# Reordering the first mixers of a two-block transformer kernel

### Which function is being tuned?

```
h = rms_norm(x, attn_norm)
q_da, k_da, v_da, rw_cols, q_mem = split(h @ w_in)        # 512, 512, 512, 1024, 256 columns
# differential attention: 4 heads x 2 maps of 64
q = rms_norm(q_da) * 64 ** -0.5 ; k = rms_norm(k_da)
p = softmax(causal(q @ k.T + alibi)) ; o = (p[:, 0] - lam * p[:, 1]) @ v
o_da = rms_norm(o, sub_gain) * (1 - lam_init)
# RWKV-7: 4 heads of 64, one step for each token
cols = cols + (prev_token(cols) - cols) * mu              # r, k, v, xw, xa, xg
w = -softplus(-(w0 + tanh(xw) @ w2)) - 0.5 ; a = sigmoid(a0 + xa @ a2) ; g = sigmoid(xg) @ g2
kk = normalize(k * k_k) ; k = k * (1 + (a - 1) * k_a) ; decay = exp(-exp(w))
state = state * decay + (state @ -kk) (kk * a)^T + v k^T ; y = state @ r
o_rw = (group_norm(y) + sum(r * k * r_k) * v) * g
# memory attention: 4 heads of 64 over 256 memory rows
mk, mv = split(rms_norm(mem) @ w_mem_kv) ; o_mem = softmax(norm(q_mem) @ norm(mk).T / 8) @ mv
x = x + concat(o_da, o_rw, o_mem) @ w_out
x = x + experts(rms_norm(x), 16 experts, 2 of one group for each token)
```

### Which lines change?

- The inputs are fetched in another order: the tokens in two pieces, a small piece of the constants, the weight `rw1`, and then the rest. The norm of the tokens goes by tile.
- The projections are cut into halves and stand in a new order; `mem_kv` comes last of them, its second half beside level 2, and `rw1` comes before `rw0`.
- TI and TT aren't set to the identity and then taken through level 0. Both are written directly: TT as the identity less the masked A, TI as the identity less its transpose, by TensorE.
- Differential attention goes beside levels 1 to 5, two steps a level, and the memory attention beside level 6 and the chain R, SA, state, Y. Its softmax has buffers of its own.
- The output sums of three of four banks begin with blocks 0 to 3 before the recurrence's norm is done, then come 6 and 7, and 4 and 5 at the end. The first fetches of expert weights that need room in the mixers' memory wait for the second memory bank to be read, where they waited for the first output sum.
- VectorE, ScalarE and GpSimd have their work in the new order; some copies went from VectorE to ScalarE (`o_da`) and so did the eviction of `memT`.

The core of the diff: the weights' order, TensorE's program, VectorE's level loop, and the fetches.

```diff
@@ -148,7 +150,7 @@
 
 
 
-MIX1_LOADS = ["rw0", "rw1", "q_mem", "mem_kv", "q_da", "k_da", "v_da", "out0", "out1"]
+MIX1_LOADS = ["rw1", "rw0", "q_mem", "q_da", "k_da", "v_da", "mem_kv", "out0", "out1"]
 SPLIT2 = (["vg", "kv", "q", "rec", "xd", "gate", "v", "u"]
           + [f"mg{n}{half}" for n in (3, 1, 0, 2) for half in range(2)] + ["out0_2", "out1_2"])
 MIX2_LOADS = (["vg", "kv", "q", "cmp0", "rec", "cmp1", "xd", "gate", "v", "u"]
...
-            e.wait_ge(got_consts, 16)
-            e.wait_ge(normed.sem, normed.at("x"))
-            turn_rows("hT", hn, KD)
-            e.wait_ge(bank[("hT", 6)].free, bank[("hT", 6)].turn)
-            project_channels("rw0", hT)
+            def memory_step(n):
+
+                if n < 4:
+                    memory_scores(n)
+                if 0 < n < 5:
+                    memory_turn(n - 1)
+                if n > 1:
+                    memory_values(n - 2)
+
+            def da_step(n):
+                if n < 8:
+                    da_scores(n)
+                if 0 < n < 9:
+                    da_turn(n - 1)
+                if n > 1:
+                    da_values(n - 2)
+
+            def gram(name):
+                _, left, right, _ = GRAMS[name]
+                fills = [claim(("gram", name, half)) for half in range(2)]
+                for c in range(4):
+                    for half in range(2):
+                        rr = H64[half]
+                        t = e.matmul(fills[half].ap[:, c * P:(c + 1) * P], left[rr, c, :], right[rr, c, :], start=True,
+                                     stop=True)
+                        if c == 3:
+                            t.then_inc(fills[half].full, 1)
+
+            e.wait_ge(got_first, 16)
+            for i in range(NT):
+                e.wait_ge(normed.sem, normed.at(f"x{i}"))
+                for h in range(2):
+                    f = claim(("hT", i, h))
+                    for d in range(4):
+                        t = e.transpose(f.ap[:, d * P:(d + 1) * P], hn[:, i, (4 * h + d) * P:(4 * h + d + 1) * P], ident)
+                    t.then_inc(f.full, 1)
+            project_channels("rw1", hT, 0, turned="hT")
+            project_channels("rw1", hT, 2)
             e.wait_ge(normed.sem, normed.at("mem"))
             turn_rows("memT", mem, KD)
-            project_channels("rw1", hT)
-            project_tokens("q_mem", hT, 256, 256)
+            project_channels("rw0", hT, 0)
 
             e.wait_ge(got_params, 16)
+            e.wait_ge(got_consts, 16)
             e.wait_ge(ra.sem, ra.at("lora"))
             e.wait_ge(rv.sem, rv.at("sg"))
...
                 if c:
                     tgt.then_inc(fg.full, 1)
-            e.wait_ge(bank[("memT", 6)].free, bank[("memT", 6)].turn)
-            project_tokens("mem_kv", memT)
+            project_channels("rw0", hT, 2)
+            project_tokens("q_mem", hT, 0, 256)
+            project_tokens("q_mem", hT, 1, 256)
             e.wait_ge(ra.sem, ra.at("kk_square"))
             f = claim("kk2")
-            e.matmul(f.ap, PM("pair"), tmp.rearrange("p c s -> p (c s)"), start=True, stop=True).then_inc(f.full, 1)
-            e.wait_ge(normed.sem, normed.at("q_mem"))
-            turn_rows("qmT", q_mem, 2)
-            project_tokens("q_da", hT)
+            e.matmul(f.ap, PM("pair"), n2f, start=True, stop=True).then_inc(f.full, 1)
+            project_tokens("q_da", hT, 0)
             e.wait_ge(rv.sem, rv.at("bonus_in"))
             f = claim("bonus")
             e.matmul(f.ap, PM("pair"), tmp.rearrange("p c s -> p (c s)"), start=True, stop=True).then_inc(f.full, 1)
-            e.wait_ge(normed.sem, normed.at("mk"))
...
-            e.wait_ge(bank[("mkT", 0)].free, bank[("mkT", 0)].turn)
-            e.wait_ge(bank[("qmT", 0)].free, bank[("qmT", 0)].turn)
-            memory_scores(0)
-            e.wait_ge(normed.sem, normed.at("q_da"))
-            turn_rows("qT", q_da, 4)
-            project_tokens("k_da", hT)
-            memory_turn(0)
-            memory_scores(1)
-            e.wait_ge(normed.sem, normed.at("k_da"))
-            turn_rows("kT", k_da, 4)
-            memory_values(0)
-            project_tokens("v_da", hT)
-            memory_turn(1)
-            memory_scores(2)
+            project_tokens("q_da", hT, 1)
+            e.wait_ge(normed.sem, normed.at("q_mem"))
+            turn_rows("qmT", q_mem, 2)
+            project_tokens("k_da", hT, 0)
             f = claim("vT")
             for c in range(2):
...
-            memory_turn(2)
-            memory_scores(3)
-            for gi, (dst, left, right, mask) in enumerate(GRAMS):
-                fills = [claim(("gram", gi, half)) for half in range(2)]
+            project_tokens("k_da", hT, 1)
+            e.wait_ge(normed.sem, normed.at("q_da"))
+            turn_rows("qT", q_da, 4)
+            gram("C")
+            gram("D")
+            project_tokens("v_da", hT, 0)
+            e.wait_ge(normed.sem, normed.at("k_da"))
+            turn_rows("kT", k_da, 4)
...
-                        rr = H64[half]
-                        t = e.matmul(fills[half].ap[:, c * P:(c + 1) * P], left[rr, c, :], right[rr, c, :], start=True,
-                                     stop=True)
-                        if c == 3:
-                            t.then_inc(fills[half].full, 1)
-            memory_values(2)
-            memory_turn(3)
-            e.wait_ge(bank[("qT", 2)].free, bank[("qT", 2)].turn)
+                    t = e.transpose(f.ap[:, c * P:(c + 1) * P], level[half][:, c, :], ident)
+                t.then_inc(f.full, 1)
+            gram("B")
             e.wait_ge(bank[("kT", 2)].free, bank[("kT", 2)].turn)
-            da_scores(0)
-            memory_values(3)
-            e.wait_ge(ra.sem, ra.at("T_start"))
-            e.wait_ge(rv.sem, rv.at("T_start"))
-            e.wait_ge(bank[("v_da", 1)].free, bank[("v_da", 1)].turn)
-
-
-            for lv in range(7):
+            da_step(0)
+            e.wait_ge(bank[("memT", 6)].free, bank[("memT", 6)].turn)
+            project_tokens("mem_kv", memT, 0)
+
+            def beside(lv, part):
+
+                if lv < 6:
+                    if (lv, part) == (2, 1):
+                        project_tokens("mem_kv", memT, 1)
+                    else:
+                        da_step(2 * lv + part - (1 if lv < 3 else 2))
+                else:
+                    memory_step(part)
+                if (lv, part) == (4, 1):
+                    e.wait_ge(normed.sem, normed.at("mk"))
+                    turn_rows("mkT", mk, 2)
+                if (lv, part) == (5, 1):
+                    for key in ("mkT", "qmT"):
+                        e.wait_ge(bank[(key, 0)].free, bank[(key, 0)].turn)
+
+            for lv in range(1, 7):
                 for half in range(2):
                     e.wait_ge(masked.sem, masked.at(f"{lv}{half}"))
-                    if lv:
-                        e.wait_ge(bank[("TT", lv - 1, half)].free, bank[("TT", lv - 1, half)].turn)
+                    done = bank[("TT", lv - 1, half) if lv > 1 else ("X", 0, half)]
+                    e.wait_ge(done.free, done.turn)
                     f = claim(("X", lv, half))
                     blk = level[half + 2 * (lv % 2)]
                     for c in range(4):
                         t = e.matmul(f.ap[:, c * P:(c + 1) * P], blk[:, c, :], TI[:, half, c, :], start=True, stop=True)
                     t.then_inc(f.full, 1)
-                da_scores(lv + 1)
-                if lv:
-                    da_values(lv - 1)
+                beside(lv, 0)
+                if lv == 1:
+                    e.wait_ge(rv.sem, rv.at("T_first"))
                 for half in range(2):
                     x = bank[("X", lv, half)]
                     e.wait_ge(x.free, x.turn)
@@ -867,14 +916,13 @@
                     for c in range(4):
                         t = e.matmul(f.ap[:, c * P:(c + 1) * P], X[:, half, c, :], TT[:, half, c, :], start=True, stop=True)
                     t.then_inc(f.full, 1)
-                da_turn(lv)
-            da_values(6)
-
-
-            e.wait_ge(bank["bkT"].free, bank["bkT"].turn)
-            for kx in range(2):
-                if kx:
-                    e.wait_ge(bank["state"].free, bank["state"].turn)
+                beside(lv, 1)
+
+
+            for key in ("bkT", ("gram", "B", 1), ("gram", "D", 1)):
+                e.wait_ge(bank[key].free, bank[key].turn)
+
+            def first_product(kx):
                 f = claim(("R", kx))
                 for pair in range(2):
                     c = 2 * pair + kx
...
-                e.wait_ge(f.free, f.turn)
-                for half in range(2):
-                    if kx == 0:
-                        e.wait_ge(bank[("TT", 6, half)].free, bank[("TT", 6, half)].turn)
+
+            def solved(kx):
+                r = bank[("R", kx)]
+                e.wait_ge(r.free, r.turn)
                 f = claim(("SA", kx))
                 for pair in range(2):
```

(158 more changed lines are left out.)

501 lines of the change are left out of this document (261 added, 240 removed).

### What did one profiled run look like?

How to read it: one execution, slowest core, us unless ns; L and a number is a source line. 1 busy time by engine, 2 the same in 40 slices (tenths; PEclk the granted TensorE clock), 3 DMA queues, 4 the chain that set the end, 5 groups by cost and what they waited for, 6 DMA issues and landing times.

```text
span 1072.9 us, 12397 instructions
## 1 busy us (share of the span) xinstructions
PE 973.6 (91%) x5084; PEld 568.1 (53%) x5084; DVE 456.8 (43%) x992; ACT 239.2 (22%) x460; POOL 42.3 (4%) x38
## 2 busy tenths in 40 slices
PE   5997789949899999997998989979999899999995
PEld 4843368834543333333988776656767443333332
DVE  4345258532522222224658747754345522222223
ACT  2122133200100000002544446513142100000001
POOL 1011123010000000000000000000000000000000
PEclk9998889959899999998999999989999899999998
DMA  8432220007799999997473224324557899999993
GB/s 343 161 154 78 79 79 2 1 1 313 311 429 429 428 428 427 427 428 319 158 280 130 101 88 149 118 79 157 195 195 314 347 431 428 427 427 428 427 428 165
DMA packets 20910, 276.44 MB, mean 258 GB/s; under 512 B 2416, under 2 KB 2544, under 8 KB 3696
## 3 DMA queue, kind: packets, MB, share of 16 engines
q1 hardware_dynamic: 20560, 273.54, 62.3%
q10 hardware_dynamic: 288, 2.02, 0.4%
HBM read 274.51 MB, written 1.05 MB: 257 GB/s over the span
## 4 chain that ended last, share of the span: by engine, by line
PE 78%; DVE 9%; DMA 7%; ACT 2%; issue 2%; POOL 1%; POOLq 0%; SPq 0%; DVEq 0%; ACTq 0%
PE bank L1056 19%; PE bank L1072 9%; PE bank L617 7%; PE bank L1246 5%; PE bank L654 4%; PE bank L655 3%; PE bank L656 3%; PE bank L629 3%; DMA weight_ring<-in_w_dn 3%; DMA more_slots<-in_w_dn 3%; PE bank L1027 2%; PE bank L1092 2%; PE bank L1029 2%; PE bank L852 2%; DVE mixers L1761 1%
## 5 line engine op out<-in xcount | busy, mean ns | idle before, releaser
L1056 PE MATMUL bank<-more_slots,experts 128*64 128x512 f32 x592 | 134.3, 597 | 0.2
L1761 DVE TENSOR_TENSOR weight_rest<-weight_ring,w_hi 128x1024 fp32r<-128x1024 f32 (+1 forms) x72 | 83.8, 1193 | 66.4 <-ACT w_hi L1594 66.2
L1056 PE MATMUL bank<-weight_ring,experts 128*64 128x512 f32 x432 | 98.6, 598 | 0.5 <-DVE experts L1761 0.5
L1761 DVE TENSOR_TENSOR resid<-resid,bank 128x512 f32<-128x512 f32 x72 | 48.3, 683 | 91.2 <-PE bank L1093 66.7
L1594 ACT ACTIVATE w_hi<-weight_ring 128x1024 fp32r<-128x1024 f32 (+1 forms) x72 | 71.6, 1031 | 48.6 <-DMA weight_ring<-in_w_in 18.2
L617 PE MATMUL bank<-weight_ring,mixers 128*128 128x512 f32 (+1 forms) x192 | 79.7, 575 | 2.9 <-DVE mixers L1761 2.9
L1056 PEld LDWEIGHTS bank<-more_slots,experts 128*64 128x64 f32 x592 | 40.1, 137 | 73.5 <-issue 72.3
L1761 DVE TENSOR_TENSOR experts<-bank,consts 128x512 f32<-128x512 f32 x40 | 27.3, 691 | 121.0 <-PE bank L1029 118.0
L1548 ACT ACTIVATE yg_hi<-bank 128x512 fp32r<-128x512 f32 x32 | 18.8, 594 | 265.0 <-PE bank L1072 265.0
L654 PE MATMUL bank<-w_hi,x_lo 128*128 128x512 f32 (+1 forms) x176 | 71.7, 408 | 6.5 <-issue 5.8
L655 PE MATMUL bank<-w_hi,x_hi 128*128 128x512 f32 (+1 forms) x176 | 69.5, 395 | 0.0
(11 more groups left out here) (303 smaller groups left out, 1401.2 us busy)
## 6 DMA issues: line engine op xcount, KB each, us to landing
more_slots<-in_w_gu SPq DMA_DIRECT2D x37, 2048.0 KB, 18.3
weight_ring<-in_w_gu SPq DMA_DIRECT2D x27, 2048.0 KB, 16.7
more_slots<-in_w_dn SPq DMA_DIRECT2D x17, 2048.0 KB, 19.2
weight_ring<-in_w_dn SPq DMA_DIRECT2D x15, 2048.0 KB, 22.1
weight_ring<-in_w_mg SPq DMA_DIRECT2D x8, 2048.0 KB, 7.9
weight_ring<-in_w_in SPq DMA_DIRECT2D x6, 2048.0 KB, 8.8
weight_ring<-in_w_in_a SPq DMA_DIRECT2D x5, 2048.0 KB, 8.0
weight_ring<-in_w_out SPq DMA_DIRECT2D x4, 2048.0 KB, 7.7
```

The costliest lines, as they stand in the source:

```text
L1056: t = e.matmul(f.ap[H64[y], :], xg[:, 4 * h + d, 64 * y:64 * y + 64], w[:, y, d, :], start=h == 0 and d == 0, stop=h == 1 and d == 3)
L1761: return e.tensor_tensor(o, a, b, op)
```

### How fast was the old version?

| | us |
|---|---|
| median of three runs | 1074.08 |
| lowest, highest | 1072.79, 1079.47 |
| the profiled execution | 1075.04 |
| its span in the profile | 1072.9 |
| busy in the span: TensorE | 973.6 (91%) |
| busy in the span: VectorE | 456.8 (43%) |
| busy in the span: ScalarE | 239.2 (22%) |
| busy in the span: GpSimd | 42.3 (4%) |

### What happened to the run time?

The edit saved 4.5% of the run time.

The kernel after the change takes 1029.05 us (median of four runs, 1025.38 to 1034.09); the kernel before took 1074.60 us beside it (median of four, 1072.79 to 1079.47). The ratio is 0.955, 95% interval 0.9518 to 0.9583: faster by 4.5%, about 48 us by the ratio and 45.6 by the medians. The prediction had 28 us and a range down to 1035.

The account below looks back on a forecast made before the run. The prediction took TensorE to bound the first mixers. Its terms, 4 + 12 + 4 + 13 - 5 = 28 us, taken from 1074.1 gave 1046 us, 8 times in 10 between 1035 and 1058.

Parts of the forecast that it names:

- of 19.3 us I expect 12 back, since VectorE still does the same work: Between projections: half projections between each norm and its use, and memory attention moved away, give back 12 of 19.3 us.
- The start: First projection: inputs it doesn't need are fetched later, so it starts near 11.5 us instead of 15.98, gaining 4 us.
- Level 0: Recurrence's level 0: three groups of products, about 5.4 us, become eight transposes, gaining 4 us.
- The tail: Before the output sums: 10 us of early sums and the memory steps fill 15.4 idle us, clock stays up, gaining 13 us.
- The levels: Recurrence's levels: two attention steps beside one level make VectorE pace levels 1, 3 and 4, costing 5 us.
- The experts: Expert stage, moving 410 GB/s: begins no earlier than its transfers, released with the same output sums; gain should reach the end.
- The strongest way to the other side: VectorE's evictions, queued behind attention steps, hold up every level and expert transfers don't move forward; it ends at 1077 us.

### Why the prediction had the direction right and the size wrong

**The main cause.** The kernel got faster by 4.5% mostly because TensorE no longer waits between the projections. Its idle time from the first projection to the recurrence's levels went from 20.3 us to 0.07, and its mean clock there from 0.93 to 1.00. With the order at the three norms alone put back (each group of transposes right behind its projection), the kernel took 1060.6 us where the changed one took 1029.1: 31.5 of the 45.6 us. In the traces that order cost 29.1 us ahead of the levels, 22.5 of them waits of 9.0, 7.5 and 6.0 us. With three other parts undone as well (output sums begun early, level 0 written directly, the weight fetched before the constants) the kernel took 1075.8 us, as the one before the change did (0.999 of it).

**The step that failed: "of 19.3 us I expect 12 back, since VectorE still does the same work".** The prediction took the waits behind the norms, 19.3 us, and gave back 12 of them. Between the two kernels, the stage gave back 20.2 us of idle time and about 6 us of slower products, some 26 us instead of 12. The 6 us are an estimate, from the same groups of products in both traces (eight transposes took 1.97 us behind a wait and take 1.04 now). That is the miss: the whole forecast was 28 us and 45.6 were measured. Four things were wrong in the step.

- The reason was wrong. VectorE's work is nearly equal, but over the stage it had slack: it was busy 60.75 us of 138.3 before and 50.49 of 97.9 after. A norm goes through a copy and squares on ScalarE, a sum on VectorE, a power on GpSimd (1.6 to 2.9 us) and a scaling on VectorE. In the kernel with the waits put back, the transposes came 7.5 to 9.9 us behind the projection's end; in the first of the three waits VectorE was busy for 8.1 of 9.0 us, mostly with the recurrence's operands that stood ahead in its order, in the second for 2.6 of 7.5. So one wait was a queue and the others were mostly a chain of short steps. The change lays 9.8 to 15.3 us of products into each of these places, and both kinds went entirely.
- The clock was left out. Behind each wait TensorE was granted the lower of its two clocks (0.50). With the three waits kept and filled with products that nobody reads, the levels began 6.1 us earlier, 5.3 of it at and behind the waits, and the mean clock there was 1.00 where it was 0.86. The prediction had a warm clock in its term for the tail only.
- The row was misread. "12.3 us, 2 times" of waits for transposes is a sum over the whole first stage; one of them belongs to the attention's output, in the tail, and was so counted twice. Only 13.4 of the 19.3 us stand between the projections. The two lines of the kernel before:

```profile
121.54 1.97 PE L604 MATMUL bank<-consts,mixers 128*128 128x128 f32 x8 [6.40 <-DVE mixers L1761]
...
225.57 1.97 PE L604 MATMUL bank<-consts,mixers 128*128 128x128 f32 x8 [5.85 <-DVE mixers L1761]
```

- The stage's other waits, 6.8 us (one of 2.87 behind ScalarE, and smaller ones around the attention's transposes), stood in no term, and they went too.

The 29.1 us of the undone order and these 26 us are not the same quantity: in the kernel before, the memory attention stood between the projections and covered part of the norms, so its waits there were 13.4 us and not 22.5.

**The start, predicted 4 us.** The first projection begins at 11.57 us instead of 15.98, 4.4 us earlier, as forecast. With the constants fetched first again it began at 17.12 and ran 2.1 us longer besides.

**Level 0, predicted 4 us.** Done by products again it cost 4.4 us in the trace, 3.7 in the time. The count of products was the right model. The forecast's 5.4 us for the three groups don't follow from "the 1.06 us of eight", which would give 6.4 for 48; they fit the 0.89 us from the start of one group of eight to the next.

**The tail, predicted 13 us.** The forecast was that the early output sums and the memory attention would fill 15.4 idle us and the clock would stay up. The idle time fell to 4.3 us, 11.1 less. The clock did not stay up: it was 0.65 from 163 to 194 us in the profiled run, lower than the 0.70 before. With the sums at the end again the tail was 8.4 us longer in the trace, and 11.9 once the recurrence's products are compared at the same clock; the two waits, for the recurrence's norm and for its last product, were 6.4 and 2.7 us. So the size was near, and half of the reason failed.

**The levels, predicted minus 5.** Two attention steps beside one level do leave TensorE waiting for VectorE: 5.7 us in six waits, none over 1.2, where the levels before had 2.5 us idle in all. The sign was right, and the size was minus 3.2.

**The experts, the condition for the gain to reach the end.** Their transfers of 410 GB/s could have held the end back. The prediction took them as released with the same output sums as before; in fact the change releases the first of them when the second memory bank is read. They began 53.8 us earlier, and 43.4 us of gain were left at the first expert product, 40.6 in the span. No run moved this release alone; with the four other parts undone and the new release kept, the kernel was as slow as the one before. The strongest way to the other side, VectorE's queue holding up every level, did not come: in the levels VectorE was busy 35.4 of 53.8 us.

**By the terms**, ahead of the router's first transpose: predicted 4 + 12 + 4 + 13 - 5 = 28 us. Measured as idle time and work: 4.4 + 20.2 + 4.4 + 11.1 - 3.2 = 36.9 us, and with 5.6 us of faster products, 42.5. A faster clock stood in the tail's term only, where it did not come. The product time is an estimate by difference: TensorE's busy time fell by 10.0 us, 4.4 of them level 0.

### What carries over to other kernels?

Where an engine works in one fixed order, read each wait's releaser and ask how busy it was in the wait and in the whole stage. If it was idle for half of the stage, as VectorE was here, independent work put in between can take the whole wait away, not a share of it; this held for the waits that were a chain of short steps and for the one that was a queue. Cut long independent pieces into parts and lay at each wait as many as the norm is long (here 9.8 to 15.3 us of products against 7.5 to 9.9 us of norm). Before summing waits from a table, look up where in time each one stands, so that none is counted in two terms. And before pricing an edit from two traces, compare a stretch that the edit doesn't touch: here it differed by 3.4 us between two of them, and by 6.9 between two others.

### What did the hardware show?

- An idle stretch of TensorE cost more than itself. Three waits of 6.0 to 9.0 us had 5.3 us of slower products in their train: the granted clock behind each of them was 0.50. The Trainium skill, "TensorE: Matmul & The Clock Gate", section "What's actually happening", says of the clock that "the default state is throttled, and activity releases the throttle"; the run with filler in the waits, at a mean clock of 1.00 though nobody reads the results of the added products, agrees.
- The same instructions met two clocks from one execution to the next. In the changed kernel's tail TensorE idled for 0.9, 0.6 and 2.8 us. Around the last of these waits the clock fell to 0.50; it stayed there for about 24 us in the changed kernel's trace, with TensorE busy with the recurrence's and the attentions' products, and for about 3.4 us in the trace of the kernel that computes level 0 by products again. The stretch of the same 143 matmul instructions took 29.0 us or 22.1. The four runs of the changed kernel fall into two pairs, 1025.4 and 1026.6 at a mean clock of 0.970 to 0.972, and 1031.5 and 1034.1 at 0.965, which fits this; that the tail is the whole difference between the pairs was not shown, since only one of the four was traced. What decides between the two stays open.
- A power on GpSimd is long for its size. On tiles of 128x8 it took 1.64 us and on 128x16 2.90 us in the changed kernel, where VectorE's operation on 128x16 just ahead of it took 0.17 us, and in two of the three waits for a norm it was the longest single piece (2.90 of 7.5 and of 6.0 us).
